# One head routed first, twelve gather buffers from the start, and queries made with the turned rows stationary

## The edit

Head 0 and head 1 of tile 0 become routing pieces of their own, each from half of the first query quarter. Twelve buffers are open for the first gathers, in a new order, and the others open at gathers 160 and 192. All other quarters are made with the turned token rows stationary and 512 weight columns moving ("pr"), copied out by ScalarE, turned by four flips ("pq") and then scored ("ps"); those of tile 0 after the first now stand after the sums' start, between groups 0 to 3. The sums of the first modulation move into the last step of attention. In the second block some partial sums of the later modulations (`sum_ada`) change places, and one signal is merged with another; these hunks are left out below.

```diff
-        pq_at = [(ring, 0), (ring, 512), (arena, R0 + 7168), (arena, R0 + 7680)], [(arena, R0 + 5120 + 512 * n) for n in range(4)]
+        pq_at = [(arena, R0 + 10240), (arena, R0 + 5632), (arena, R0 + 7168), (arena, R0 + 7680)], [(arena, R0 + 5120 + 512 * n) for n in range(4)]
         pqT = [[area(tensor, o, 4 * P).rearrange("p (s n) -> p s n", s=4) for tensor, o in pq_at[tt]] for tt in range(QT)]
+        query_rows = area(arena, R0 + 10240, 512)
...
-        rows_early = [area(ring, D * i, D) for i in range(8)] + [area(arena, o, D) for o in (30368, 32800, 33824)]
+        row8 = sb("row8", D)[:]
+        rows_early = [area(ring, D * i, D) for i in range(8)] + [row8] + [area(arena, o, D) for o in (30368, 32800, 33824)]
         rows_early += [area(arena, D * i, D) for i in range(8)]
-        OPENED = {0: range(0, 11), 128: range(11, 15), 160: range(15, 19)}
+        OPENED = {0: (0, 1, 2, 3, 4, 5, 8, 10, 11, 6, 7, 9), 160: range(12, 16), 192: range(16, 20)}
         rows_late = [area(arena, 12288 + D * i, D) for i in range(13)]
-        for i in (8, 9, 10):
+        for i in (8, 9, 10, 11):
             rows_late.insert(i, rows_early[i])
-        for i in (15, 16, 17):
+        for i in (16, 17, 18):
             rows_late.insert(i, rows_early[i])
...
-        PIECES = ((0, 0, 2), (0, 2, 2), (0, 4, 4), (1, 0, 4), (1, 4, 4))
-        ROUTE_AT = {1: 1, 5: 2, 11: 3, 18: 4}
-        KEYS_AT = {3: (0, 2), 4: (0, 3), 9: (1, 0), 10: (1, 1), 14: (1, 2), 16: (1, 3)}
-        NORM1_AT, QUERY1_AT = 1, 2
+        PIECES = ((0, 0, 1), (0, 1, 1), (0, 2, 2), (0, 4, 4), (1, 0, 4), (1, 4, 4))
+        ROUTE_AT = {1: 2, 5: 3, 11: 4, 18: 5}
+        KEYS_AT = {1: (0, 1), 3: (0, 2), 4: (0, 3), 9: (1, 0), 11: (1, 1), 14: (1, 2), 16: (1, 3)}
+        ADA_JOBS = ("columns", 0, 1)
+        NORM1_AT, QUERY1_AT = 2, 3
...
-        d_jobs += [("wo", n, 0) for n in range(2)] + [("o", i) for i in (5, 6, 7)]
-        d_jobs += [("hnT", 0, b) for b in range(2)] + [("yT", 1)] + [("wo", n, 1) for n in range(2)]
+        d_jobs += [("wo", n, 0) for n in range(2)] + [("o", i) for i in (5, 6)]
+        d_jobs += [("hnT", 0, b) for b in range(2)] + [("o", 7), ("yT", 1)] + [("wo", n, 1) for n in range(2)]
...
+            if i == len(STEPS) - 2:
+                a_jobs += [("ada", job) for job in ADA_JOBS]
...
-            a_jobs += [("pq", 0, n), ("ps", 0, n)]
-        a_jobs += [("ada", job) for job in ADA_JOBS]
-        a_jobs += [("pq", 0, 2), ("pq", 0, 3), ("ps", 0, 2), ("ps", 0, 3)]
+        for half in range(2):
+            a_jobs += [("pq", 0, 0, half), ("ps", 0, 0, half)]
+        for n in range(1, 4):
+            a_jobs += [("pr", 0, n), ("pq", 0, n), ("ps", 0, n)]
         a_jobs += [("hnT", 1, b) for b in range(2)]
         QUARTERS1 = (2, 0, 1, 3)
         for n in QUARTERS1:
-            a_jobs += [("pq", 1, n), ("ps", 1, n)]
+            a_jobs += [("pr", 1, n), ("pq", 1, n), ("ps", 1, n)]
...
-            pool.wait_ge(a_full.sem, a_at["ps", 0, 1] + 1)
+            pool.wait_ge(a_full.sem, a_at["ps", 0, 0, 0] + 1)
...
-                elif n == 6:
+                elif buffer_of[n] in (6, 7):
                     pool.wait_ge(d_full.sem, d_at["wo", 1, 1] + 1)
-                elif n == 8:
+                elif buffer_of[n] == 9:
                     pool.wait_ge(hn_in_psum.sem, 1)
-                elif n == 9:
-                    pool.wait_ge(a_full.sem, a_at["ada", ADA_JOBS[-1]] + 1)
-                elif 11 <= buffer_of[n] < 15:
-                    pool.wait_ge(a_full.sem, a_at["pq", 1, 0] + 1)
-                elif buffer_of[n] >= 15:
-                    pool.wait_ge(a_full.sem, a_at["pq", 1, 1] + 1)
+                elif 12 <= buffer_of[n] < 16:
+                    pool.wait_ge(a_full.sem, a_at["pr", 1, 0] + 1)
+                elif buffer_of[n] >= 16:
+                    pool.wait_ge(a_full.sem, a_at["pr", 1, 1] + 1)
...
 
+            def first_modulation():
+                for job in ADA_JOBS:
+                    if job == "columns":
+                        evac(("ada", job), lambda b: [(mod[:, 0, 0:2], b[:, 0:2 * KD].rearrange("p (m k) -> p m k", m=2))])
+                    else:
+                        evac(("ada", job), lambda b: [(gates[0][:, job * 512:(job + 1) * 512], b[:, :])], scale=0.5)
...
+                if i == 7:
+                    first_modulation()
...
+                if what == "pr":
+                    evac((what, tt, n), lambda b: [(query_rows, b[:, :])])
+                    return
...
+            def evac_half(what, half):
+                segs = slice(2 * half, 2 * half + 2)
+                dst = pqT[0][0][:, segs] if what == "pq" else ps[0][:, segs]
+                evac((what, 0, 0, half), lambda b: [(dst, b[:, 256 * half:256 * half + 256].rearrange("p (s n) -> p s n", s=2))])
+
+            evac_half("pq", 0)
             root(("subln", 1))
-            evac_query("pq", 0, 0)
-            evac_query("ps", 0, 0)
-            evac_query("pq", 0, 1)
-            spread_rows(0)
-            evac_query("ps", 0, 1)
-            soft(0)
-            for job in ADA_JOBS:
-                if job == "columns":
-                    evac(("ada", job), lambda b: [(mod[:, 0, 0:2], b[:, 0:2 * KD].rearrange("p (m k) -> p m k", m=2))])
-                else:
-                    evac(("ada", job), lambda b: [(gates[0][:, job * 512:(job + 1) * 512], b[:, :])], scale=0.5)
+            for what, half in (("ps", 0), ("pq", 1), ("ps", 1)):
+                evac_half(what, half)
+            for piece in range(2):
+                spread_rows(piece)
+                soft(piece)
             sc_e.wait_ge(d_free.sem, len(d_jobs))
             hn_in_psum.mark(ac.activation(hn_side[0], hn[0], ACT.Copy))
-            for what, n in (("pq", 2), ("pq", 3), ("ps", 2), ("ps", 3)):
-                evac_query(what, 0, n)
...
             for group in range(QT * GROUPS):
                 gelu_group(group)
+                if group in (0, 2, 3):
+                    for what in ("pr", "pq", "ps"):
+                        evac_query(what, 0, max(group, 1))
...
-                diag_group(group)
                 turn, odd = divmod(group - QUERY1_AT, 2)
                 if 1 <= turn <= 4:
                     evac_query("ps" if odd else "pq", 1, QUARTERS1[turn - 1])
+                if 0 <= turn < 4 and odd:
+                    evac_query("pr", 1, QUARTERS1[turn])
+                diag_group(group)
...
+            def first_query(half):
+                if half == 0:
+                    pe.wait_ge(ld_wq[0], 16)
+                a_full.mark(query_columns(a_bank(("pq", 0, 0, half)), 0, 0, range(2 * half, 2 * half + 2)))
+
+            def first_scores(half):
+                pe.wait_ge(a_free.sem, a_at["pq", 0, 0, half] + 1)
+                bank = a_bank(("ps", 0, 0, half))
+                for j in range(2 * half, 2 * half + 2):
+                    last = te.matmul(bank[:, j * NK:(j + 1) * NK], pqT[0][0][:, j], keysT[:, j], start=True, stop=True)
+                a_full.mark(last)
+
             def query(tt, n):
                 pe.wait_ge(ld_wq[n], 16)
+                bank = a_bank(("pr", tt, n))
+                for k in range(KD):
+                    last = te.matmul(bank[:, :], hnT[:, k, P * tt:P * tt + P], wq_chunk[n][:, k], start=(k == 0), stop=(k == KD - 1))
+                a_full.mark(last)
+
+            def turn_query(tt, n):
+                pe.wait_ge(a_free.sem, a_at["pr", tt, n] + 1)
                 bank = a_bank(("pq", tt, n))
-                a_full.mark(query_columns(bank, tt, n, range(4)))
-
-            def query_half(n, half):
-                bank = bank_of(("pq", 1, n), a_at, lane_a)
-                if half == 0:
-                    pe.wait_ge(ld_wq[n], 16)
-                    bank = a_bank(("pq", 1, n))
-                last = query_columns(bank, 1, n, range(2 * half, 2 * half + 2))
-                if half == 1:
-                    a_full.mark(last)
+                for j in range(4):
+                    last = flip(bank, j * P, query_rows[:, j * P:(j + 1) * P], P, P)
+                a_full.mark(last)
...
+                if i == 7:
+                    pe.wait_ge(ada_used.sem, ada_count(0, False))
+                    for job in ADA_JOBS:
+                        a_full.mark(over_partitions(a_bank(("ada", job)), 0, job))
...
-            values(7)
...
             pe.wait_ge(hn_ready.sem, 1)
             for b in range(2):
                 turn_hn(0, b, d_bank(("hnT", 0, b)), d_full)
+            values(7)
             pe.wait_ge(d_free.sem, d_at["hnT", 0, 1] + 1)
-            query(0, 0)
+            first_query(0)
             pe.wait_ge(y_ready.sem, 2)
             turn_y(1)
-            key_scores(0, 0)
-            query(0, 1)
-            key_scores(0, 1)
+            first_scores(0)
+            first_query(1)
+            first_scores(1)
             pe.wait_ge(d_free.sem, d_at["yT", 1] + 1)
             for n in range(2):
                 write_out(n, 1)
```

(76 more changed lines are left out.)

## The computation

```python
def chunk(xc):                      # 128 tokens
    q = (xc @ w_query).reshape(PEER_CHUNK, PEER_HEADS, 2, PEER_SUBKEY_DIM)
    s = jnp.einsum('chpd,hpnd->chpn', q, sub_keys).astype(jnp.float32)
    s1, i1 = lax.top_k(s[:, :, 0], PEER_TOPK)
    s2, i2 = lax.top_k(s[:, :, 1], PEER_TOPK)
    cand = (s1[..., :, None] + s2[..., None, :]).reshape(PEER_CHUNK, PEER_HEADS, PEER_TOPK * PEER_TOPK)
    best, flat = lax.top_k(cand, PEER_TOPK)
    ...
    experts = e1 * PEER_N_KEYS + e2
    g = jax.nn.softmax(best, axis=-1)
    u_sel = jnp.take(u, experts, axis=0)
    act = jax.nn.gelu(jnp.einsum('cd,chkd->chk', xc, u_sel).astype(jnp.float32), approximate=False)
    v_sel = jnp.take(v, experts, axis=0)
    return jnp.einsum('chk,chkd->cd', (g * act).astype(v.dtype), v_sel)
```

## Where the time went without the edit

| | before |
|---|---|
| median of 3 runs | 1559.12 us (1558.95 to 1562.28) |
| the profiled execution: its own time, its span | 1567.71 us, 1566.0 us |
| busy: TensorE, VectorE, ScalarE, GpSimd | 79%, 66%, 27%, 37% |
| DMA, whole span | 435.45 MB, mean 278 GB/s |
| granted TensorE clock, mean of the span | 0.88 |

### Its profile

One profiled execution on the slowest core, in us unless ns is written; L12 is line 12 of the kernel. 1 busy time (PEld: TensorE's weight loads), 2 busy tenths in 40 slices (PEclk: granted clock), 3 DMA queues, 4 the chain that ended last, 5 costly groups with the idle time before them and its releaser, 6 DMA issues.

```text
span 1566.0 us, 17603 instructions
## 1 busy us (share of the span) xinstructions
PE 1234.9 (79%) x6525; PEld 896.2 (57%) x6525; DVE 1037.7 (66%) x1910; ACT 428.2 (27%) x741; POOL 586.0 (37%) x644
## 2 busy tenths in 40 slices
PE   6988996776478654646565467999999999999997
PEld 4455763343244221222222123989999999899997
DVE  6777465878466867486655654677778788755546
ACT  1156113011011111111111112333335654344332
POOL 4140044766666766767667675000101000000000
PEclk9997987778688867868877788999999999999999
DMA  9816176999989999999999999677849566345562
GB/s 333 332 54 218 55 260 233 373 367 346 393 317 343 389 363 366 408 361 370 364 360 396 355 363 369 230 252 258 291 162 325 169 219 226 125 137 173 169 211 89
DMA packets 179996, 435.45 MB, mean 278 GB/s; under 512 B 13913, under 2 KB 84642, under 8 KB 179926
## 3 DMA queue, kind: packets, MB, share of 16 engines
q0 software_dynamic: 84384, 306.26, 51.4%
q1 hardware_dynamic: 94502, 126.18, 24.1%
q10 hardware_dynamic: 1040, 2.10, 0.4%
HBM read 433.44 MB, written 2.14 MB: 278 GB/s over the span
## 4 chain that ended last, share of the span: by engine, by line
PE 46%; POOL 22%; issue 12%; DVE 9%; DMA 5%; another core or an unknown queue 3%; ACT 3%; SPq 0%; DVEq 0%; POOLq 0%
POOL arena L797 18%; PE quad L1507 14%; PE quad_a L1613 7%; PE quad_a L1521 6%; POOL ring L797 4%; PE quad L1461 4%; PE quad_a L1307 3%; PE quad L1289 2%; PE quad_a L1206 2%; DMA ring<-in_ffn_w_gu_dram 2%; PE quad_a L1461 1%; PE quad_a L1693 1%; PE quad_a L1535 1%; DMA arena<-in_w_ada_dram 1%
## 5 line engine op out<-in xcount | busy, mean ns | idle before, releaser
L1461 PE MATMUL quad_a<-arena 128*128 128x512 f32 x384 | 197.8, 677 | 147.6 <-DMA arena<-in_peer_v_dram,arena 110.7
L1461 PEld LDWEIGHTS quad_a<-arena 128*128 128x128 f32 x384 | 83.0, 221 | 261.8 <-issue 244.6
L797 POOL DMA_INDIRECT arena<-in_peer_v_dram,arena x193 | 185.6, 962 | 93.5 <-issue 56.8
L797 POOL DMA_INDIRECT arena<-in_peer_u_dram,arena x168 | 175.1, 1042 | 90.0 <-issue 47.6
L1507 PE MATMUL quad<-u_hi,w_hi 128*128 128x256 f32 x704 | 199.0, 283 | 3.3 <-DVE u_lo L2047 3.3
L1507 PE MATMUL quad<-u_lo,w_hi 128*128 128x256 f32 x704 | 198.9, 282 | 0.0
L1507 PE MATMUL quad<-u_hi,w_lo 128*128 128x256 f32 x704 | 198.7, 282 | 0.0
L1983 DVE TENSOR_TENSOR w_lo<-ring,w_hi 128x2048 fp32r<-128x2048 f32 x66 | 150.8, 2290 | 61.9 <-ACT w_hi L995 61.5
L2145 DVE CUSTOM_DVE_ANT_0 arena<-arena,quad_a 128x1024 f32<-128x1024 f32 x123 | 147.5, 1220 | 23.3 <-DMA arena<-in_peer_u_dram,arena 18.8
L1461 PE MATMUL quad<-arena 128*128 128x512 f32 x204 | 112.2, 702 | 56.7 <-DMA arena<-in_peer_v_dram,arena 51.6
L989 ACT ACTIVATE arena<-ident,arena 128x128 f32<-128x128 f32 x192 | 61.5, 392 | 347.1 <-issue 182.1
(11 more groups left out here) (387 smaller groups left out, 2410.2 us busy)
## 6 DMA issues: line engine op xcount, KB each, us to landing
ring<-in_ffn_w_gu_dram SPq DMA_DIRECT2D x44, 1024.0 KB, 9.3
arena<-in_w_ada_dram POOLq DMA_DIRECT2D x60, 512.0 KB, 6.6
ring<-in_ffn_w_down_dram SPq DMA_DIRECT2D x22, 1024.0 KB, 5.0
ring<-in_w_mix_in_dram SPq DMA_DIRECT2D x20, 1024.0 KB, 6.4
arena<-in_peer_w_query_dram SPq DMA_DIRECT2D x4, 2048.0 KB, 8.3
ring<-in_w_ada_dram POOLq DMA_DIRECT2D x12, 512.0 KB, 10.9
arena<-in_w_in_dram SPq DMA_DIRECT2D x3, 2048.0 KB, 35.0
arena<-in_w_out_dram SPq DMA_DIRECT2D x2, 2048.0 KB, 11.4
```

Source lines behind the costliest of these rows:

```text
L797: gp.indirect_dma_start(out=rows_of(n), out_offset=None, in_=t["peer_" + kind][0], in_offset=bass.IndirectOffsetOnAxis(ap=expert[tt][:, sl ...
L1461: last = te.matmul(sum_side[tt][:, cols], diag[:, i % DIAGS], rows_of(n)[:, cols], start=(slot == pe_slots[0]), stop=(slot == pe_slots[-1] ...
```

## Measured

The kernel now needs 0.77% more time.

| | before | after |
|---|---|---|
| median, the two side by side on one chip | 1562.12 us | 1573.41 us |
| ratio, 95% interval | | 1.0077 (1.0055 to 1.0099) |
| profiled execution: its span | 1566.0 us | 1579.8 us |
| first gather, last gather issued | 206.5, 957.7 us | 202.9, 966.8 us |
| DMA busy, GB/s over the span | 278 | 276 |

The change costs 0.8%, about 12 us; a gain of 19 us was forecast. The gathers begin 3.6 us earlier and their last one is issued 9.1 us later, so the gather stage itself, from the first gather to the last one issued, grew from 751.2 to 763.9 us. Executions of one kernel differ by 10 us and more: the profiled one of the changed kernel took 1581.5 us, 8 us above its median, and that of the kernel before 1567.7 us, also above its own. So differences of a few us between two traces are not laid to the change.

The account below looks back on a forecast made before the run. The gather stage was taken as bound by the DMA, 0.97 busy at 373 GB/s. Gains of 6 us (start), 11 and 4 (holes), less 2 for new waits, took 19 us off 1559: 1540 us, range 1527 to 1553.

Parts of the forecast that it names:

- the term for new waits: In the gather stage: 2 us taken off the gain for new waits at twelve buffers.
- off the path: In the query quarters: the turns add a ScalarE copy and four flips per quarter, said not to lengthen the critical path.
- The first hole: DMA busy 0.33 at 240 to 260 us, 13 us lost; gelu of group 0 ahead of tile 0's queries regains 11.
- The second hole: DMA busy 0.39 at 430 to 440 us, 6 us lost in tile 1's queries; 512 moving columns regain 4.
- The start: Before the first gather: routing one head saves 10 us, modulation sums moved into attention take back 4; 6 us gained.
- The way to the other side: Gather stage: twelve buffers up to gather 160 and waiting sums make holes of over 30 us: 1568 us; slower 0.08.

## Looking back

### Why the prediction was wrong

The forecast was 19 us faster, 1540 us; measured were 1573.41 us beside 1562.12 us, 0.8% slower.

- **The main cause: ScalarE's program order.** The change puts the making of a group's diagonals behind the copies of tile 1's queries and scores, and the square root for tile 1's norm behind the copies of a query quarter of tile 0. Those copies wait for TensorE, TensorE's sums wait for the diagonals, and VectorE waits for the root; meanwhile no buffer comes free and the gathers stop. In the changed kernel TensorE waited 64.6 us for diagonals between 200 and 600 us (the kernel before has no such line among its longest waits), and the DMA moved nothing from 280 to 290 us, while VectorE waited for the root. Moving the diagonals alone behind the copies in the kernel before cost 0.75% (1575.49 beside 1562.52 us), as much as the whole change. In the changed kernel, diagonals put back took the ratio to the kernel before from 1.0077 to 1.0002, the root put ahead took it to 0.9986, and both to 0.9954. From the first gather to the last one issued, the four kernels without either order took 748.3 to 751.2 us, the four with one or both 762.0 to 765.4 us; so the trace of a single repair shows no shorter gather stage, and only both together do. The sum of TensorE's waits is not the loss: 34.1 us of them are left with both repairs.
- **The step that failed: the term for new waits.** The prediction's sum allowed 2 us for new waits, laid them to twelve buffers, and called the additional copy and flips of each quarter "off the path", without a reason. The two orders cost 1.2%, some 19 us, as the difference between the changed kernel and the one with both repairs shows. ScalarE's copies are short, but they wait, and what stands behind them waits too: at 371 to 403 us ScalarE did 1.2 us of copies and waited 30 us before six diagonals. The wide queries' second copy isn't needed for this, since the moved diagonals cost as much with the old, narrow queries; and with both orders repaired the copies and flips are still there and the kernel is faster than before. So it was the moved lines, which the diff shows, that were put at nothing.
- **The first hole: read by its last wait only.** The prediction gave 11 of 13 us back at 240 to 260 us, because the gelu of group 0 would no longer stand behind tile 0's queries. With that alone on the kernel before, the hole moved from 240 to 250 us, and the time stayed (ratio 1.0008): the next thing in the row, the sums of group 0 on TensorE, stood behind the same queries. In the changed kernel this stretch did fill (DMA share 0.33 to 0.77), by the program because two of the queries had been moved behind the first sums, which was not tried alone; but a hole then stood at 280 us, where ScalarE waited for such a query ahead of the root.
- **The second hole: closed as forecast, its reason not shown.** The issue pauses of up to 2.4 us in TensorE's narrow queries (40.4 us in all from 200 to 600 us) are not in the changed kernel's list, and the hole at 430 to 440 us closed (0.39 to 1.02). But in the kernel before it closed as well (1.01) when only the later buffers were opened later, and when only the diagonals were moved, with the narrow queries in place and 10.7 and 19.1 us of pauses. So that the wide queries closed it may be luck; they were not tried alone. The holes at 400, 450 and 510 us outweighed this gain.
- **The start: right.** The first gather was forecast 6 us earlier. It came at 202.9 us instead of 206.5 in the two traces of the table. Over all traces it came at 199.9 to 202.9 us in the four traces with the change (mean 201.2) and at 205.2 to 207.8 us in the four without (mean 206.5), 5.3 us earlier. Half a query took 3.7 us, as forecast.
- **The way to the other side.** As the strongest rival to its forecast the prediction named sums that wait behind queries, which is near the cause, but tied it to twelve buffers and holes of over 30 us, and gave slower 8%. The rival's 1568 us came near the measured time, but for another reason. The buffers were not it: the kernel before with its later buffers opened at 160 and 192 gathers instead of 128 and 160 kept its time (ratio 0.9999, 0.9973 to 1.0026).
- **What remains.** With both orders repaired the change is worth 0.46% (interval 0.20 to 0.73%), some 7 us, not 19; of the gather stage's 751.2 us 748.6 remain. Which of the smaller holes hold the rest was not tried. From the last gather's issue to the end the traces took 601.6 to 613.0 us, the changed kernel the longest and the one with both repairs the shortest, and both have three long waits for weights there where the kernel before has two; so this spread is not laid to the change.

### What to carry to other kernels

An engine that is busy 27% of the time, as ScalarE was here, can still hold up the bottleneck, if work that others need stands in its program behind a copy that waits for a third engine. When a diff moves a line on such an engine, write down for each item what it waits for and who waits for it, and put what frees buffers (diagonals, roots, gelus) ahead of what only prepares later work. And before counting a hole as gained, ask which wait comes next: removing the last one may only move the hole by the few gathers that the free buffers take, as it did here from 240 to 250 us.

### What was not expected of the hardware

TensorE's rows in the changed kernel end well before those that wait for them go on. The timeline of TensorE from 360 us:

```profile
381.06 1.05 PE L1358 MATMUL quad_a<-arena 128*128 128x128 f32 x8
381.95 7.03 PE L1344 MATMUL quad_a<-arena 128*128 128x512 f32 x16
403.53 5.46 PE L1489 MATMUL quad<-ring,arena 128*128 128x512 f32 x8 [14.55 <-ACT arena L1001]
```

The scores end at 382.1 us and the query at 389.0 us, yet ScalarE's copies of them begin at 393.35 and 402.60 us, 11 and 14 us later. The granted clock was 1.00 (2.4 GHz) from 382.0 to 393.3 us and 0.51 (1.2 GHz) from 393.3 to 402.6 us, though TensorE shows no row after 389.0. Another query of the same form begins at 272.75 us, with the clock at 1.00 from 272.5 to 280 us; its rows end at 279.63 us and the copy begins at 279.66. Since such a copy waits by the program for TensorE's signal alone, the reader's wait, and not the end of the matmuls' rows, is what to go by in such a stretch. Whether the rows run ahead or the signal came late was not tried. The Trainium skill's page "Perfetto Trace Analysis", section "Tensor Engine Instruction (MATMUL, LD_WEIGHTS)", says that the profiler's end of a matmul is an estimate. The 11 and 14 us fit that, but no run here measures the true end.
